# Transposing the normed tiles of two norm stages by DMA instead of on TensorE

## The diff under test

The 16 transposes of each tile in `post1` and `post2` leave TensorE. SyncE issues one transposing DMA per tile from the normed tile (128x2048 bf16) straight into `hT2` or `hT3`, once both halves are written; VectorE then multiplies the landed tile by the gain in place, in one operation of 2048 columns where there were two of 1024 out of a bank. ScalarE waits for the DMA before it writes over a buffer of normed tiles. In SyncE's order the stores of the residual sum to `x1s` come behind all eight transposes of `post1`, and the transposes of `post2` are laid between the loads back.

```diff
+    turned = [flag(f"turned{j}") for j in range(2)]
...
 (tensor)
-        def post_flip(stage, turn, i, xn_s):
-            for half in range(2):
-                bk = fill(turn, (stage, i, half), pev, stage, i, half)
-                if half == 0:
-                    w.wait_ge(pn, stage, "lo", i)
-                else:
-                    w.wait_ge(phi, stage, i)
-                flip(bk, [xn_s[i % 2][:, (half * 8 + j) * 128:(half * 8 + j + 1) * 128] for j in range(8)], stage, i, half)
...
-            if cbk == 3 or (cbk == 2 and i >= 4):
-                mix_step()
...
-                        w.wait_ge(pev, "post1", i, 1)
+                        w.wait_ge(pev, "post1", i)
...
-        for at_, (part, i) in enumerate(FD_LAST):
+        for part, i in FD_LAST:
             down(3, part, i)
-            if at_ >= 16:
-                fd_step()
...
-                w.wait_ge(pev, "post2", i, 1)
+                w.wait_ge(pev, "post2", i)
...
 (scalar, post_one)
                 if i >= 2:
-                    w.wait_ge(mm, stage, i - 2, 1)
+                    w.wait_ge(turned[i % 2], stage, i - 2)
...
 (vector, post_two)
             if j >= 2:
                 i = j - 2
-                for half in range(2):
-                    w.wait_ge(mm, stage, i, half)
-                    norm_evict(bank(stage, i, half), half, gi, out(i), pev, stage, i, half)
+                w.wait_ge(turned[i % 2], stage, i)
+                v.tensor_tensor(out=out(i), in0=out(i), in1=gcol[:, gi, :].unsqueeze(2).to_broadcast([128, 16, 128]), op=ALU.mult).then_inc(pev.sem, pev.up(stage, i))
...
 (sync)
+        def turn(stage, i, xn_s, out):
+
+            w.wait_ge(pn, stage, "lo", i)
+            w.wait_ge(phi, stage, i)
+            sp.dma_start_transpose(out=out, in_=xn_s[i % 2]).then_inc(turned[i % 2].sem, turned[i % 2].up(stage, i, by=16))
+
+        for j in range(8):
+            if j + 3 < 8:
+                residual(j + 3)
+            turn("post1", j, xn1, hT2[:, :, j * 128:(j + 1) * 128])
         for j in range(8):
             w.wait_ge(padd, "post1", j)
             sp.dma_start(out=x1_d[j * 128:(j + 1) * 128, :], in_=m1[j]).then_inc(spilled[j].sem, spilled[j].up(0, by=16))
-            if j + 3 < 8:
-                residual(j + 3)
         for i in range(8):
             if i < 2:
-                w.wait_ge(mm, "post1", 7, 1)
+                w.wait_ge(mm, "mx", 3, 7)
...
         back(3)
+        for i in range(2):
+            turn("post2", i, xn2, hT3[i])
         w.wait_ge(mm, "fd", 3, 2, 7)
         back(4)
         back(5)
+        turn("post2", 2, xn2, hT3[2])
         w.wait_ge(mm, "fd", 3, 3, 7)
+        turn("post2", 3, xn2, hT3[3])
         back(6)
         back(7)
         w.wait_ge(fev, 3, 7)
         gain(2, 3)
+        for i in range(4, 8):
+            turn("post2", i, xn2, hT3[i])
```

More of the change, by code:

```diff
@@ L367, in tensor @@
         w = Met(pe)
-        heads, other, dense, little, every, low = Turn([0, 1, 2, 3]), Turn([4, 5, 6, 7]), Turn([0, 1, 2]), Turn([3, 4, 5, 6, 7]), Turn(list(range(8))), Turn([0, 1, 2, 3])
+        heads, other, dense, little, every = Turn([0, 1, 2, 3]), Turn([4, 5, 6, 7]), Turn([0, 1, 2]), Turn([3, 4, 5, 6, 7]), Turn(list(range(8)))
         emptied = {}
@@ L611, in tensor, with ff_up @@
             group(bk[:, :], [(mixT[:, k, i * 128:(i + 1) * 128], wt[:, k, :]) for k in range(16)], "mx", cbk, i)
-            if cbk == 3 or (cbk == 2 and i >= 4):
-                mix_step()
-        def ff_up(fc, half, between=None):
+        def ff_up(fc, half):
             wt = k3(weights(("ffu", fc)), 32)
@@ L622, in ff_up @@
                     for i in range(half * 4, half * 4 + 4):
-                        w.wait_ge(pev, "post1", i, 1)
+                        w.wait_ge(pev, "post1", i)
                 group(bk[:, :], [(wt[:, c0 + k, :], hT2[:, k, halves(half)]) for k in range(16)], which, fc, half)
-                if between is not None:
-                    between()
         for fc in range(4):
-            ff_up(fc, 0, mix_step)
+            ff_up(fc, 0)
         for fc in range(4):
@@ L1357, in vector @@
         for i in range(8):
-            for half in range(2):
-                w.wait_ge(pev, "post1", i, half)
+            w.wait_ge(pev, "post1", i)
             w.wait_ge(padd, "post1", i)
-        w.wait_ge(mm, "post1", 7, 1)
         ff_mul(0, 0, 1)
```

## The computation

```python
y_a = short_conv_branch(a_x, a_b, a_c, conv_w[i], w_a_out[i])
y_b = gla_branch(q, k, v, og, a_lr, w_alpha_up[i], b_alpha_up[i], gla_head_gain[i], w_b_out[i])
mix = jax.nn.sigmoid(gate_a) * y_a + jax.nn.sigmoid(gate_b) * y_b
x = x + rms_norm(mix @ w_mix_out[i], g_post_mix[i])      # mixer; D_MODEL = 2048
h = rms_norm(x, g_pre_ffn[i])                            # stage "post1" makes h, transposed
f = (jax.nn.silu(h @ w_ff_gate[i]) * (h @ w_ff_up[i])) @ w_ff_down[i]   # D_FF = 5632
x = x + rms_norm(f, g_post_ffn[i])                       # feed-forward layer
h = rms_norm(x, g_pre_ple[i])                            # stage "post2" makes h, transposed
e = jax.nn.sigmoid(h @ w_ple_gate[i]) * (p[i] @ w_ple_proj[i])
x = x + rms_norm(e, g_post_ple[i])

def rms_norm(x, gain):                                   # in float32, cast back
    return x * lax.rsqrt(jnp.mean(x * x, axis=-1, keepdims=True) + EPS) * gain
```

## Baseline

| | |
|---|---|
| median of 3 runs | 1949.56 us (1948.32 to 1950.12) |
| the profiled execution | 1951.39 us |
| its span, slowest core | 1949.9 us (cores 1943.3 to 1949.9) |
| TensorE busy | 1886.4 us (97%), matmuls of the transposes (L389) 50.3 us, x656 |
| VectorE busy | 922.8 us (47%) |
| ScalarE busy | 578.1 us (30%) |
| GpSimd busy | 304.9 us (16%) |
| chain that ended last | PE 91%, DMA 5%, VectorE 1%, ScalarE 1%, issue 1% |
| DMA queues, share of 16 engines | GpSimd's 43.7%, SyncE's 8.9% |

### Its profile

One profiled execution on the slowest core, in us unless ns is written; L12 is line 12 of the kernel. 1 busy time (PEld: TensorE's weight loads), 2 busy tenths in 40 slices (PEclk: granted clock), 3 DMA queues, 4 the chain that ended last, 5 costly groups with the idle time before them and its releaser, 6 DMA issues.

```text
span 1949.9 us, 27185 instructions; the slowest of 8 cores (1943.3 to 1949.9 us)
## 1 busy us (share of the span) xinstructions
PE 1886.4 (97%) x9616; PEld 896.6 (46%) x9616; DVE 922.8 (47%) x1424; ACT 578.1 (30%) x1158; POOL 304.9 (16%) x305
## 2 busy tenths in 40 slices
PE   5999999999999999999999999999999999998896
PEld 3644455544444444444444444444444444444342
DVE  5736666534555456316565556556551101115416
ACT  4644545200212221125512222222220101005645
POOL 0010112000112211100022222223221000000233
PEclk9999999999999999999999999999999999999998
DMA  9840222742645574767565546536538455468154
GB/s 241 223 69 1 44 44 39 114 76 33 94 79 87 87 114 83 130 123 195 162 108 87 93 71 114 87 65 108 87 66 131 78 86 80 75 130 180 31 98 173
DMA packets 49936, 194.30 MB, mean 100 GB/s; under 512 B 3435, under 2 KB 4843, under 8 KB 43788
## 3 DMA queue, kind: packets, MB, share of 16 engines
q0 software_dynamic: 38816, 137.44, 43.7%
q1 hardware_dynamic: 10988, 55.13, 8.9%
HBM read 313.20 MB, written 16.78 MB: 169 GB/s over the span
## 4 chain that ended last, share of the span: by engine, by line
PE 91%; DMA 5%; DVE 1%; issue 1%; ACT 1%; DVEq 0%; SPq 0%; ACTq 0%; POOLq 0%
PE bank L383 90%; DMA arena<-xp 2%; DMA arena<-x 1%; PE bank L389 1%; DMA arena<-w_ple 1%; DMA arena<-w_fd 1%; DVE arena L1068 1%; ACT arena L738 0%; DVE arena L1466 0%; DVE arena L1096 0%; DVE arena L1109 0%; DVEq L1716 0%; ACT arena L893 0%; DVE arena L1323 0%; ACT arena L1010 0%
## 5 line engine op out<-in xcount | busy, mean ns | idle before, releaser
L383 PE MATMUL bank<-arena 128*128 128x512 bf16 (+2 forms) x8896 | 1853.1, 369 | 24.9 <-DVE arena L1068 11.9
L383 PEld LDWEIGHTS bank<-arena 128*128 128x128 bf16 (+1 forms) x8896 | 850.3, 98 | 994.7 <-issue 51.2
L1141 DVE TENSOR_TENSOR arena<-arena 128x1024 bf16<-128x1024 bf16 x280 | 191.7, 706 | 71.9 <-PE bank L383 48.9
L843 ACT ACTIVATE arena<-bank 128x512 f32<-128x512 f32 x168 | 100.2, 596 | 354.3 <-PE bank L383 347.9
L879 ACT ACTIVATE arena<-bank 128x512 bf16<-128x512 f32 x64 | 38.1, 595 | 351.8 <-DVE arena L1428 267.1
L1428 DVE TENSOR_TENSOR arena<-bank,arena 128x512 f32<-128x512 f32 x32 | 22.1, 691 | 251.9 <-PE bank L383 251.7
L1663 POOL TENSOR_TENSOR arena<-arena 128x512 f32<-128x512 f32 x56 | 71.9, 1285 | 310.1 <-ACT arena L843 310.0
L1265 DVE TENSOR_TENSOR arena<-bank,arena 128x512 f32<-128x512 f32 x56 | 38.5, 687 | 155.1 <-ACT arena L849 87.0
L1068 DVE TENSOR_TENSOR arena<-bank,arena 128x1024 bf16<-128x1024 bf16 x64 | 74.9, 1215 | 13.3 <-PE bank L389 13.3
L1666 POOL TENSOR_TENSOR arena<-arena 128x512 f32<-128x512 f32 x56 | 71.3, 1274 | 26.7 <-ACT arena L843 25.2
L389 PE MATMUL bank<-arena 128*128 128x128 bf16 x656 | 50.3, 226 | 21.3 <-DVE arena L1096 18.9
(11 more groups left out here) (118 smaller groups left out, 1041.0 us busy)
## 6 DMA issues: line engine op xcount, KB each, us to landing
arena<-w_ffu POOLq DMA_DIRECT2D x44, 1024.0 KB, 9.9
arena<-w_gate POOLq DMA_DIRECT2D x24, 1024.0 KB, 9.8
arena<-w_fd POOLq DMA_DIRECT2D x16, 1408.0 KB, 13.5
arena<-x SPq DMA_DIRECT2D x16, 1024.0 KB, 19.9
arena<-w_conv POOLq DMA_DIRECT2D x8, 1536.0 KB, 13.9
arena<-xp SPq DMA_DIRECT2D x8, 1024.0 KB, 16.2
arena<-w_mix POOLq DMA_DIRECT2D x4, 2048.0 KB, 23.1
x1s<-arena SPq DMA_DIRECT2D x8, 1024.0 KB, 6.2
```

Source lines behind the costliest of these rows:

```text
L383: ins = pe.matmul(out, lhsT=l, rhs=r, start=(start and j == 0), stop=(stop and j == len(pairs) - 1), skip_group_check=again)
L843: a.activation(out=out, in_=bank(st.tag, n, key)[:, :], func=AF.Copy).then_inc(prod.sem, prod.up(st.tag, n, name))
L1141: v.tensor_tensor(out=slot_of(st, n, m), in0=x, in1=y, op=op).then_inc(wsum.sem, wsum.up(st.tag, n, m))
```

## On the chip

The kernel now needs 3.4% more time.

The change makes the kernel slower: 2017.91 us median of 4 runs (lowest 2011.06) against 1949.55 us, a ratio of 1.034 with a 95% interval of 1.029 to 1.0389, so about 66 us. Ratios here leave out runs in which one die ran at a lower clock and medians do not, so where the two differ the lowest run is given as well.

The account below looks back on a forecast made before the run. It took TensorE as busy nearly throughout, chained with VectorE and ScalarE in both norm stages. Losses of 30 and 4 us, together 34, minus some 8 us slipping into waits, gave +26 us: 1976 us, between 1942 and 2030.

Parts of the forecast that it names:

- The direction: Whole kernel: predicted slower, +26 us; chances slower 0.74, within 0.2% 0.06, faster 0.2.
- the first stage's size: First norm stage: tile 7 scaled at 996 against 965.6 before, 30 us lost with a 7 us landing.
- its landing plus 5.3 us: VectorE's chain: once about 2 us of latency are no longer hidden, each tile takes L + 5.3 us, L issue to landing.
- 7 us from issue to landing: Transposing copy in the crowded stretch: estimated at 5 to 9 us, most likely 7.
- the forecast's own formula: First stage: tile 7 scaled at 900.4 + 7 x 5.3 + 8L + 2.3 = 939.8 + 8L, L from issue to landing.
- the 8 us of other work: Both stages: some 8 us of other work slips into the waits, taken off the 34 us lost together.
- the second stage, put at 4 us lost: Second norm stage: the 5.74 us wait goes, but late copies cost more; 4 us lost after its saved transposes.
- the third tile's copy: Second stage: tile 2's copy queues behind two reloads of 1 MB, part of the 4 us lost.
- the chain of the last four tiles: Second stage: tiles 4 to 7 form the same chain as the first stage, part of the 4 us lost.
- At most 17.0 us of transposes: TensorE: 16 transposes per tile removed, 1.06 us each tile, for 16 tiles at most 17.0 us.
- The 10.4 us: TensorE: three waits for VectorE's eviction, 10.4 us together, said to be tied to the removed transposes.
- the 3.2 us landing: First stage: breaks even at L = 3.2; with landings within about 3 us, the kernel would take about 1934 us.

## Review

### Why the prediction was wrong, and where it was right

**The direction was right; the first stage's size came out by errors that cancel.** The forecast was that VectorE, which waits in order for each copy, would turn copy latency into lost time, 22 to 30 us in the first stage. The first eviction of the down projection, which stands behind all of that stage, moved by 22.8 us on the median core. The mechanism held: a tile was to take its landing plus 5.3 us, and the last tiles, which landed in 4.4 us, were scaled 9.70 us apart (964.92 and 974.62). But a copy was taken to last 7 us from issue to landing (5 to 9); it lasts 4.3 to 4.4 in a quiet stretch. With that, tile 7 would have been scaled at about 975 us by the forecast's own formula, and with 7 us at 996; TensorE went on behind it at 984.5, since tiles 1 and 2 met the residual's and the weights' transfers (two loads of `w_ffu` among them, which took 18.7 us to land) and VectorE waited 6.78 and 9.07 us for the two copies. On the median core that restart came 20.4 us later than before (983.6 against 963.2), and the mark behind it moved by more, not by less: the 8 us of other work that were to slip into the waits did not show. That the stage still came out near the forecast is luck. With plain copies of the same 256-byte runs the stage lost as much (22.0 us), so the transposing was not what cost there; with the scaling moved behind the next tile's norm, 9.6 us of it came back.

**The step that failed is the second stage, put at 4 us lost.** Split at the first eviction of the down projection and at the last product of the embedding layer, it lost 29.4 us on the median core and 40.6 on the slowest, which sets the time. The forecast feared for the third tile's copy, behind two reloads, and for the chain of the last four tiles. It was the first tile's copy: it can be issued only once the down projection has left the memory it lands in, and the same matmuls release the embedding layer's weight loads. On the slowest core it landed after 35.1 us, VectorE stood still for 39.64 us, and TensorE waited 38.2 us over four tiles. **The main cause of the slowdown is this crowding: a copy in 256-byte pieces beside large weight loads.** With those loads cut to a sliver, which leaves the layer stale weights, the changed kernel took 1980.3 us and no copy of that stage over 8.3 us, while the same cut in the kernel before was worth 4 us; so some 33 of the 66 us are it. The other half is the first stage (22.8 us on the median core) and what the chain of waits costs in the second stage with those loads out of the way (6.2 us). Plain copies, which leave the tiles untransposed, tell what about the copy matters. In 4 KB rows, with all loads in place, those of this stage landed within 11 us on every core and the kernel took 1986.5 us; in 256-byte runs they landed after up to 35.4 us again and the kernel took 2005.3 us. The last four tiles were harmless: from the last eviction of the down projection to the last product the change is 7.5 us quicker (142.7 against 150.2, medians of the cores).

The Trainium skill, "DMA: Bandwidth & Descriptors", section "Queues, rings and completion order", says that each DMA engine takes turns between its queues packet by packet. The 797 and 523 packets of the two queues in 14 us, at 98.2% and 7.0% of the engines' time, of the run with plain copies in 256-byte runs agree with it roughly: turns that are even in packets are very uneven in bytes. The changed kernel's own window does not: there the transposing copy had 643 packets in 10 us and the loads 55, at 70.8% and 67.7% of the engines' time.

**The saving was right and was spent elsewhere.** At most 17.0 us of transposes were to leave TensorE, and 17.1 did (50.3 to 33.2 us). But its other matmuls took 11.4 us more, the same 8,896 of them, which the forecast left out. The waits lowered the granted clock. Windows of the changed kernel's slowest core; columns: window and its length, busy time and instructions of each engine, granted clock, DMA share, GB/s:

```profile
880.00:923.00 43.00, 42.76 (x199) 19.20 (x196) 22.61 (x23) 18.97 (x43) 1.40 (x2) 1.00 0.59 132
923.00:946.00 23.00, 0.38 (x2) 0.14 (x3) 10.10 (x10) 10.07 (x22) 0.00 (x0) 0.55 0.82 195
946.00:976.00 30.00, 29.20 (x128) 12.74 (x126) 16.24 (x14) 22.10 (x29) 0.00 (x0) 0.95 0.29 54
985.00:1016.00 31.00, 30.82 (x132) 13.23 (x131) 11.81 (x9) 2.39 (x4) 2.11 (x3) 0.92 1.04 268
...
1823.00:1837.00 14.00, 5.75 (x18) 2.11 (x18) 5.05 (x5) 3.90 (x7) 0.00 (x0) 0.74 1.13 189
1859.00:1912.00 53.00, 41.32 (x153) 16.31 (x152) 27.81 (x26) 34.74 (x67) 18.37 (x10) 0.86 0.29 49
```

With TensorE idle from 923 to 946 us the granted clock averaged 0.55 of 2.4 GHz, near its lower level of 1.2 GHz, and 0.95 and 0.92 in the busy stretches after a wait; 18 matmuls that take 4.04 us elsewhere took 5.75. Busy time times the missing share of the clock comes to some 11 us over these rows, an estimate.

**Waits that were to go.** The 10.4 us in which TensorE waited for evictions of transposed tiles were tied to the transposes, and are gone with them; 73.8 us of waits for the scaling came in their place. The forecast named the 3.2 us landing at which the first stage breaks even; the quiet landing of 4.4 us alone was over it.

How the loss of the first stage divides between plain latency and crowded copies was read from waits only; no run took the other transfers away there.

### What to carry to other kernels

A DMA that stands between two engines in a tight chain must be costed by what else is in flight when it is issued, not by its size: ask which event releases it, and what large transfer the same event releases. Copies in small pieces lose to queues of large ones, so either give them rows of kilobytes, or hold the loads back until they have landed. Where an engine has to wait for a transfer, let it first do the work that the next transfer needs; here that order alone was worth some 29 of the 66 us. That share and the 33 us of crowding overlap, as a late copy delays every tile behind it; no run had both mended.

### What the runs showed of the hardware that was not expected

- A transposing copy of 128x2048 bf16 lands in 4.3 to 4.4 us in a quiet stretch, a plain copy in 256-byte runs in 4.1 to 4.3, one in 4 KB rows in 2.9 to 3.2. The Trainium skill, "Advanced Engine Details and Errata", section "X-Bar Transpose (TRN2)", says that transposing DMAs are as fast as regular ones, with 350 to 400 GB/s expected. Against a plain copy in equal runs that agrees, against one in 4 KB rows it does not. Nor does the rate: this copy, in a window of 4 us, moved 184 to 236 GB/s in all but the first slice in which its packets ran, and the measurement decides:

```profile
GB/s 82 0 0 82 0 0 0 164 0 0 0 0 0 0 0 64 207 223 228 205 212 228 207 207 195 220 223 202 236 207 212 233 215 202 233 202 184 205 210 213
```

- Beside weight loads such a copy can bring all 16 engines down to a mean of 38 GB/s for 10 us, both queues at about 70% of the engines' time. The plain copy in like pieces left the loads their speed (181 GB/s in all). Why the two stall each other is open.
- SyncE was held by each issue of a transposing copy for 1.5 to 2 us where it was alone and up to 21.6 us where it was crowded (core 2), against 0.6 us for the plain one in like runs.
